# Gathers of the first expert table begin beside the products for q; each engine has its own list of steps

**Trace summary.** One profiled execution on the slowest core, in us unless ns is written; L12 is line 12 of the kernel. 1 busy time (PEld: TensorE's weight loads), 2 busy tenths in 40 slices (PEclk: granted clock), 3 DMA queues, 4 the chain that ended last, 5 costly groups with the idle time before them and its releaser, 6 DMA issues.

```text
span 3463.6 us, 41681 instructions
## 1 busy us (share of the span) xinstructions
PE 3060.5 (88%) x16774; PEld 2353.4 (68%) x16774; DVE 1954.7 (56%) x3223; ACT 1067.4 (31%) x1969; POOL 1263.4 (36%) x1169
## 2 busy tenths in 40 slices
PE   7999999987787787777787888899988999999999
PEld 6788889986333333333333334888888989999998
DVE  1798746455677767645444444655555545454453
ACT  1001234442111111120000002444445544556553
POOL 0543232223555555545555553222222322221121
PEclk9999999998999989998888898999999999999999
DMA  4344444447999999989999996322222334444444
GB/s 164 129 155 142 144 183 179 163 147 267 408 422 421 421 420 419 417 349 422 421 422 422 421 421 269 110 98 98 98 98 98 110 107 174 159 160 166 162 147 146
DMA packets 118848, 837.90 MB, mean 242 GB/s; under 512 B 12928, under 2 KB 14976, under 8 KB 17920
## 3 DMA queue, kind: packets, MB, share of 16 engines
q0 software_dynamic: 73728, 536.90, 37.6%
q1 hardware_dynamic: 40320, 287.33, 23.1%
q10 hardware_dynamic: 4608, 10.99, 0.9%
HBM read 833.08 MB, written 2.10 MB: 241 GB/s over the span
## 4 chain that ended last, share of the span: by engine, by line
PE 63%; DMA 22%; DVE 5%; ACT 4%; POOL 3%; issue 2%; ACTq 0%; DVEq 0%; POOLq 0%
PE ps L718 63%; DMA float_at<-v_tab,float_at 22%; DVE float_at L1849 2%; POOL float_at L2550 1%; ACT float32r_at L1312 1%; DVE float32r_at L1825 1%; POOL float_at L2561 1%; POOL float32r_at L2494 1%; DMA float_at<-x 0%; DVE float_at L2224 0%; POOL float_at L2582 0%; DVE float_at L2289 0%; ACT float_at L1650 0%; ACT L1687 0%; PE ps L734 0%
## 5 line engine op out<-in xcount | busy, mean ns | idle before, releaser
L718 PE MATMUL ps<-float_at 128*128 128x512 f32 (+6 forms) x6612 | 1817.1, 442 | 350.7 <-DMA float_at<-v_tab,float_at 252.2
L718 PEld LDWEIGHTS ps<-float_at 128*128 128x128 f32 (+2 forms) x6612 | 1109.7, 197 | 1020.4 <-issue 628.0
L718 PE MATMUL ps<-float32r_at 128*128 128x256 f32 (+1 forms) x9952 | 1322.5, 292 | 12.5 <-POOL float32r_at L2494 5.2
L718 PEld LDWEIGHTS ps<-float32r_at 128*128 128x128 f32 x9952 | 1248.9, 193 | 43.6 <-issue 23.7
L1825 DVE TENSOR_TENSOR float32r_at<-float_at,float32r_at 128x512 fp32r<-128x512 f32 x629 | 539.5, 888 | 564.4 <-ACT float32r_at L1312 564.0
L2224 DVE CUSTOM_DVE_ANT_0 float_at<-float_at 128x2048 f32<-128x2048 f32 x256 | 583.7, 2292 | 393.3 <-DMA float_at<-u_tab,float_at 387.1
L2481 POOL TENSOR_TENSOR float32r_at<-float_at,float32r_at 128x512 fp32r<-128x512 f32 x223 | 298.6, 1341 | 1129.2 <-ACT float32r_at L1312 1129.2
L1312 ACT ACTIVATE float32r_at<-float_at 128x512 fp32r<-128x512 f32 x852 | 480.5, 620 | 248.8 <-PE ps L718 248.8
L2561 POOL DMA_INDIRECT float_at<-v_tab,float_at x256 | 377.3, 1474 | 482.9 <-PE ps L718 462.2
L2550 POOL DMA_INDIRECT float_at<-u_tab,float_at x256 | 334.2, 1306 | 113.2 <-issue 76.4
L1849 DVE SCALAR_TENSOR_TENSOR float_at<-float_at 128x256 f32<-128x256 f32 (+4 forms) x574 | 282.8, 556 | 35.5 <-ACT float_at L1690 22.6
(11 more groups left out here) (224 smaller groups left out, 1199.9 us busy)
## 6 DMA issues: line engine op xcount, KB each, us to landing
float_at<-weights SPq DMA_DIRECT2D x272, 1024.0 KB, 4.8
float_at<-u_tab,float_at POOLq DMA_INDIRECT x256, 12.7
float_at<-v_tab,float_at POOLq DMA_INDIRECT x256, 12.5
float_at<-x ACTq DMA_DIRECT2D x2, 1024.0 KB, 16.9
float_at<-bcT ACTq DMA_DIRECT2D x8, 256.0 KB, 4.4
float_at<-x ACTq DMA_DIRECT2D x1, 2048.0 KB, 10.5
float_at<-rel_rev ACTq DMA_DIRECT2D x1, 2048.0 KB, 10.2
out<-float_at SPq DMA_DIRECT2D x8, 256.0 KB, 2.6
```

The costliest lines, as they stand in the source:

```text
L718: return te.matmul(out_, lhsT, rhs, start=start, stop=stop, skip_group_check=True)
```

**Starting point.**

- median of 3 executions: 3463.24 us (3462.65 to 3466.22)
- the profiled execution: 3464.93 us, span 3463.6 us
- busy, share of the span: TensorE 88%, VectorE 56%, GpSimd 36%, ScalarE 31%
- chain that ended last: TensorE 63%, DMA for rows of the second table 22%
- TensorE waiting for rows of the second table, 1080 to 2200 us: 209.4 us in 49 waits
- issue of a gather to its landing, median: 12.7 us (first table), 12.5 us (second)
- TensorE on blocks of q, 764.73 us on: 63.57 us for 532 products of 128x256, 48 to a block: 5.7 us a block
- data moved, 700 to 813 us (the blocks of q): 149 GB/s, VectorE busy 60.84 us, ScalarE 48.26 us

**Task.**

```python
def block(xb):                                   # 128 tokens
    q = (xb @ w_q).reshape(128, 8, 2, 128)
    s = jnp.einsum('thcd,hcnd->thcn', q, sub_keys)
    s_top, i_top = lax.top_k(s, 16)
    cand = s_top[:, :, 0, :, None] + s_top[:, :, 1, None, :]
    cand_idx = i_top[:, :, 0, :, None] * 128 + i_top[:, :, 1, None, :]
    ...
    best, pos = lax.top_k(cand, 16)
    expert = jnp.take_along_axis(cand_idx, pos, axis=-1)
    gates = jax.nn.softmax(best, axis=-1)
    u_sel = u_tab[expert]                        # first table
    v_sel = v_tab[expert]                        # second table
    act = jax.nn.gelu(jnp.einsum('td,thkd->thk', xb, u_sel))
    return jnp.einsum('thk,thkd->td', gates * act, v_sel)
```

**Change tried.** Four rows of the first table are gathered at fixed steps of the products for q, and 12 more behind the dot product that frees their buffer; those 12 dots are done there too. The second head's routing is done there as well. Thereafter the rows of the first table run four groups ahead of the second table's up to group 15, three up to 31, two up to 47, and then one; groups 16, 32 and 48 gather none of the first table. TensorE, ScalarE and VectorE each have a list of routing and tile steps of their own, with the steps of one head or tile a group or more apart between engines. The first half's tile steps are spread over groups 33 to 50.

```diff
+EARLY_ROWS = 12
+LEAD = [4 if n < 16 else 3 if n < 32 else 2 if n < 48 else 1 for n in range(64)]
+U_GROUPS = [[k for k in range(n + (LEAD[n - 1] if n else 4), min(64, n + 1 + LEAD[n]))] for n in range(64)]
 def plan_routing():
...
+    for j, i in enumerate((38, 50, 60, 76)):
+        put(i, "route", 0, 0, j)
+    for j, i in enumerate((100, 105, 113, 136)):
+        put(i, "route", 0, 1, j)
+    for j, i in enumerate((44, 54, 64, 73, 150, 170, 190, 210)):
+        put(i, "tokens", 0, 0, j)
+    for k in range(4):
+        put(88 + 2 * k, "fetch", 0, 0, k)
+    for k in range(EARLY_ROWS):
+        put(130 + 10 * k, "dot", 0, 0, k)
+        put(133 + 10 * k, "fetch", 0, 0, k + 4)
+    return due
...
+def plan_groups():
+    pe, act, act_late, dve = ([[] for _ in range(64)] for _ in range(4))
+    for r, (t, h) in enumerate((t, h) for t in range(2) for h in range(8) if t or h > 1):
+        pe[2 * r].append(("route", t, h, 0))
+        act_late[2 * r].append(("route", t, h, 0))
+        dve[2 * r + 1].append(("route", t, h, 1))
+        dve[2 * r + 2] += [("route", t, h, 2), ("route", t, h, 3)]
+        act[2 * r + 2].append(("route", t, h, 3))
+    for j in range(4):
+        n = 33 + j // 2
+        pe[n].append(("tile", 0, 0, j))
+        dve[n + 1].append(("tile", 0, 0, j))
+        act_late[n + 1].append(("tile", 0, 0, j))
+        dve[40 + j // 2].append(("tile", 0, 0, 5 + j))
+        act_late[40 + j // 2].append(("tile", 0, 0, 5 + j))
+        dve[43 + j].append(("low", 0, 0, j))
+        dve[47 + j].append(("tile", 0, 0, 9 + j))
+    pe[37].append(("tile", 0, 0, 4))
+    act_late[37].append(("tile", 0, 0, 4))
+    dve[38].append(("tile", 0, 0, 4))
+    act_late[38].append(("tile", 0, 0, 13))
+    return pe, act, act_late, dve
...
 # ScalarE
-            else:
-                se.wait_ge(gemm_done, DONE_AT[FIRST["a_in"] - 1])
...
-        coefficients(0)
+        for n in range(EARLY_ROWS // GRP):
+            coefficients(n)
         for n in range(NGROUP):
             t, g = group_of(n)
-            for step in ROUTE_GROUP[n]:
+            for step in ACT_GROUP[n]:
                 peer_step(*step)
-            if n + 1 < NGROUP:
-                coefficients(n + 1)
             if n == 0:
                 diagonals(0)
-            if n + 1 < NGROUP:
+            ahead = n + 1 < NGROUP and (n == 0 or U_GROUPS[n] != [n + 1])
+            if ahead:
                 diagonals(n + 1)
+            for k in [3] * (n == 0) + U_GROUPS[n]:
+                coefficients(k)
+            if n + 1 < NGROUP and not ahead:
+                diagonals(n + 1)
+            for step in ACT_LATE[n]:
+                peer_step(*step)
...
 # VectorE
         linear(FIRST["w_q"], PAIR["w_q"], 16, 16, None, route_tick)
-        u_dots(0)
+        for n in range(EARLY_ROWS // GRP):
+            coefficients(n)
         for n in range(NGROUP):
-            for step in ROUTE_GROUP[n]:
+            for step in DVE_GROUP[n]:
                 peer_step(*step)
-            if n + 1 < NGROUP:
-                u_dots(n + 1)
+            for k in [3] * (n == 0) + U_GROUPS[n]:
+                for i in range(GRP):
+                    u_dot(k, i)
+                coefficients(k)
...
 # GpSimd
+        def fetch_tick(n, s):
+            if (n, s) in ROUTE_DUE and ROUTE_DUE[n, s][0] == "fetch":
+                row = ROUTE_DUE[n, s][3]
+                u_gather(row // GRP, row % GRP)
+
-        ticks(FIRST["w_q"], 16)
-        u_gathers(0)
+        ticks(FIRST["w_q"], 16, fetch_tick)
         for n in range(NGROUP):
-            if n + 1 < NGROUP:
-                u_gathers(n + 1)
+            for k in U_GROUPS[n]:
+                for i in range(GRP):
+                    u_gather(k, i)
             v_gathers(n)
```

More of the change, by code:

```diff
@@ L189 @@
 BRANCH_DUE, BRANCH_REST = plan_branches()
+EARLY_ROWS = 12
+LEAD = [4 if n < 16 else 3 if n < 32 else 2 if n < 48 else 1 for n in range(64)]
+U_GROUPS = [[k for k in range(n + (LEAD[n - 1] if n else 4), min(64, n + 1 + LEAD[n]))] for n in range(64)]
 def plan_routing():
-    steps = [("route", 0, 0, j) for j in range(4)] + [("tokens", 0, 0, j) for j in range(8)]
-    steps += [("route", t, h, j) for t in range(2) for h in range(8) for j in range(4) if (t, h) != (0, 0)]
-    due, groups = {}, []
@@ L197, in plan_routing @@
[L197 to L208, removed]
@@ L209, in plan_routing, with put @@
-    assert not steps
-    return due, groups
-ROUTE_DUE, ROUTE_GROUP = plan_routing()
+    due = {}
+    def put(i, *step):
+        while (FIRST["w_q"] + i // 16, i % 16) in due:
+            i += 1
+        due[FIRST["w_q"] + i // 16, i % 16] = step
+    for j, i in enumerate((38, 50, 60, 76)):
[4 more added lines that the diff above has]
+        put(i, "tokens", 0, 0, j)
@@ new lines, in plan_routing @@
+    for k in range(4):
[4 more added lines that the diff above has]
+    return due
+ROUTE_DUE = plan_routing()
+def plan_groups():
[20 more added lines that the diff above has]
+    return pe, act, act_late, dve
@@ L216, in plan_cores @@
+PE_GROUP, ACT_GROUP, ACT_LATE, DVE_GROUP = plan_groups()
 def plan_cores(events, n_steps):
@@ L995, in peer_step @@
                 tokens(j)
-            else:
+            elif kind == "tile":
                 finish_tile(t, j)
@@ L1006, in tensor_program @@
             t, g = group_of(n)
-            for step in ROUTE_GROUP[n]:
+            for step in PE_GROUP[n]:
                 peer_step(*step)
@@ L1015, in tensor_program @@
                         te.wait_ge(htok_copied, 8)
+                        te.wait_ge(acc_free_act, FREED[PAIR["w_q"] + 7])
                 te.wait_ge(v_rows[i], 16 * (n + 1))
@@ L1532, in finish_tile @@
                               bias=Pm("eps_rms")).then_inc(tile_root, 1)
+            elif j == 13:
                 se.wait_ge(tile_r2, t + 1)
@@ L1597, in scalar_program @@
         se.dma_start(small_w, a_small).then_inc(small_loaded, 16)
-        for j in range(13):
+        for j in (0, 1, 2, 3, 4, 13, 5, 6, 7, 8):
             finish_tile(1, j)
@@ L2193, in finish_tile @@
                 last.then_inc(tile_scaled, 1)
-                if t == 0:
-                    tile_low(t, g)
             else:
@@ L2211, in peer_step @@
                 finish_tile(t, j)
+            elif kind == "low":
+                tile_low(t, j)
+            elif kind == "dot":
+                u_dot(j // GRP, j % GRP)
         def route_tick(n, s):
@@ L2215, in route_tick, with u_dot, coefficients @@
                 peer_step(*ROUTE_DUE[n, s])
-        def u_dots(n):
+        def u_dot(n, i):
             t, g = group_of(n)
[L2219 to L2226, removed]
+            k = g * GRP + i
+            if k == 0:
+                ve.wait_ge(htok_copied, 4 * t + 4)
+            ve.wait_ge(u_rows[i], 16 * (n + 1))
+            ve.tensor_tensor_reduce(out=u_buf[i], in0=u_buf[i], in1=h_tok[:, t, :], scale=1.0, scalar=0.0,
+                                    op0=ALU.mult, op1=ALU.add,
+                                    accum_out=dots[t][:, k:k + 1]).then_inc(u_dotted, 1)
+        def coefficients(n):
+            t, g = group_of(n)
             ks = slice(g * GRP, (g + 1) * GRP)
@@ L2540, in gpsimd_program, with u_gather @@
         rms(1)
-        def u_gathers(n):
+        def u_gather(n, i):
             t, g = group_of(n)
[L2545 to L2551, removed]
+            k = g * GRP + i
+            if i == 0:
+                ge.wait_ge(expert_done, 8 * t + g // 4 + 1)
+            if n:
+                ge.wait_ge(u_dotted, 4 * (n - 1) + i + 1)
+            ge.indirect_dma_start(out=u_buf[i], out_offset=None, in_=u_tab, in_offset=bass.IndirectOffsetOnAxis(
+                ap=expert[t][:, k:k + 1], axis=0)).then_inc(u_rows[i], 16)
         def v_gathers(n):
```

**Estimate beforehand.** The prediction took the DMA engines to bound the gather stage. Its terms, 19 + 8 + 3 - 6 = 24 us less, gave 3439 us, with 3422 to 3462 us for 8 times in 10.

**Effect.** New time over old: 0.9942, so faster.

The changed kernel takes 3445.3 us (median of 5, 3438.5 to 3449.1), the kernel before 3463.24 us: ratio 0.9942, 95% interval 0.9929 to 0.9954. That is 17.9 us less, faster by 0.6%. The profiled execution's span is 3437.9 us, near the lower end of the five.

The account below looks back on a forecast made before the run.

Parts of the forecast that it names:

- The lists by themselves buy little; what counts is rows moved out of the stage.: Gather stage: DMA needs 20.0 us a group, TensorE 13.7, so separate step lists gain little; moving 16 first-table rows out does.
- Three groups without the first table fall from 20.0 to 13.7 us each and save 19 us.: Gather stage, groups 16, 32 and 48: without first-table gathers each falls to TensorE's 13.7 us, 3 x 6.3 = 19 us less.
- Little changes at the start: 3 us are won there, against 6 us of delay in the products for q.: First product with a second-table row, after a 23.2 us hole: 3 us won; last blocks of q: 6 us delay.
- Of the 11 us lost at the change of token half 8 are won.: Gather stage, change of token half, DMA share 0.73 for 40 us: routing and tile steps apart from dots win 8 us.
- The 6 us of delay in the products for q come from dots beside the splits.: Last blocks of q: VectorE's dots and splits take 6.3 us a block against TensorE's 5.7; 6 us delay with second ranking.
- The danger that the queues wait for each other in every block: Products for q: VectorE, ScalarE and GpSimd queues wait mutually, some 40 us stall TensorE, about 3473 us; slower given 0.10.

**Why the prediction was right, and where its steps failed.**

The forecast was 3439 us, 24 us less than before; measured were 3445.3 us, 17.9 us less. Direction and rough size came out. But the forecast gave most of the gain to the rows moved out of the stage, and the runs give it to the lists: the start of the gather stage, counted as nearly free, takes back what the early rows win.

**The main cause.** Of the 17.9 us the separate lists of steps bring nearly all: with the lists alone, and the first table gathered as before, the kernel takes 3447.96 us, 14.8 us less than the kernel before. Two parts of them are measured. Tile steps a group or more apart between engines are worth 10.2 us: with those steps put back together in groups 32 to 38 the same kernel takes 3458.19 us. ScalarE's first diagonal matrices ahead of the second group's coefficients are worth 4.5 us, when that alone is changed in the kernel before (interval 0.7 to 7.3 us; that of the 10.2 is some 6 us either way, so that the two sum to 14.7 is partly luck). The mechanism of the larger part: VectorE reached a tile step in the same group in which TensorE and ScalarE had to make its input, and stood there for 42.7 us in all; the dots behind it freed no buffers, so GpSimd issued no gathers, and the DMA engines, which bound the stage, ran at a share of 0.73 for 40 us. The Trainium skill's page "PSUM — Partial Sum Buffer" (section Engine vs sequencer instructions) says that the queues of ScalarE, VectorE and GpSimd are strict FIFO; the trace agrees: VectorE waited 19.2 us for ScalarE, the dots behind it began only afterwards though their rows had landed, and GpSimd waited 15.0 us for the first of them.

**"The lists by themselves buy little; what counts is rows moved out of the stage."** This step failed. 16 rows did leave the stage, and 8.3 MB more had moved when it began, 20 us at its pace. But beside the lists they change the time by 2.7 us, which the intervals (ratios to before of 0.9929 to 0.9954 and 0.9939 to 0.9967) do not tell from nothing, and the end of the stage by 1.5 us. The next two steps say why.

**Three groups without the first table fall from 20.0 to 13.7 us each and save 19 us.** The term was right in mechanism and size: those groups fall to 14.2, 14.7 and 13.7 us, 17.4 us less than three of 20.0. Against the kernel with the lists alone the changed one gains 15.8 us over these three groups.

**Little changes at the start: 3 us are won there, against 6 us of delay in the products for q.** This is the term that was mis-sized: 3 us were to be lost in all, and 9.4 were. That is how far the changed kernel is behind the kernel before in groups 3 to 15. Against the kernel with the lists alone, which starts earlier, it is 14.5 us. With 17.4 us won by the light groups, some 10 at the change of token half and 9.4 lost at the start, the terms come to some 18 us, near the 17.9 measured. The first product with a row of the second table comes 5.8 us later, although the lists alone would have brought it 8.6 us forward, to 844.8 us. The forecast saw that gathers of the first table, each waiting for a dot, now stand ahead of the second table's. It did not see when VectorE comes to those four dots: it is busy with earlier dots until 834 us (21.00 of 21.00 us from 813 us on), and then waits for coefficients that ScalarE makes only behind its last copy of a product for q. So the first gather of the second table is issued at 850.3 us, against 833.7 before and 837.7 with the lists alone. With 8 early rows instead of 16 (3453.3 us in all) it comes as late, at 850.1 us: there VectorE has fewer dots to do but stands 15.4 us for the same coefficients. Gathering the second table first does not help: the hole moves by a group, and the time stays at 3444.7 us. Whether dots ahead of those coefficients would make the start cheaper, no run shows.

**Of the 11 us lost at the change of token half 8 are won.** It was right in kind and a little small: 10.2 us by the times.

**The 6 us of delay in the products for q come from dots beside the splits.** The size came out near, as the products end 4.7 us later, but by luck: while the dots run, from 789 us on, TensorE stops for VectorE's splits for 0.2 us only, and for 1.7 us just before. 3.1 us come from an earlier wait, for GpSimd at 735 us, of 6.3 us instead of 3.2, and the kernel with the lists alone has that one too. The danger that the queues wait for each other in every block did not come about.

**What the prediction did not see** is that the early rows need the lists. With early rows and one list for all engines the kernel takes 3481 us, 18.4 us more than before: VectorE runs ahead of TensorE and then waits 145.7 us, 12 us a head, for scores that TensorE makes only in the same group. The forecast took the two halves of the change as independent terms; they are not.

**What to carry to other kernels.**

Where DMA bounds a stage, look at which engine's instruction frees a buffer, and put nothing ahead of it in that engine's queue that another engine has yet to make: a step that waits belongs a group later in the queue of the engine that waits. Moving transfers out of such a stage pays less than their own time: a group lost four transfers of 2.50 us and became only some 6 us shorter, because TensorE then needed its 13.7 us, and what the transfers cost where they were moved to (here 14.5 us, against the lists alone) comes off that. The rule on queues holds at that place too: there it was the coefficients that stood ahead of the dots. Test the halves of a change one by one: here one half carried the gain, and the other alone was a loss.

**What the runs showed of the hardware.**

The gathers hold 420 to 422 GB/s with a DMA share of 1.01 for hundreds of microseconds. The Trainium skill's page "DMA: Bandwidth & Descriptors" (section Specifications) gives a fabric ceiling of 435 GB/s; this case stays 3% below it.

Where a dot on VectorE and a split on GpSimd overlapped, one of the two took longer. That happened five times beside the products for q of the changed kernel: three splits took 2.5 us instead of 1.3, and two dots 3.8 us instead of 2.3.

Five executions of the changed kernel took 3438.5 to 3449.1 us, and their order follows TensorE's mean granted clock, 0.950 for the shortest and 0.944 for the longest. That does not hold in every kernel: with eight early rows an execution of 3453.3 us had 0.947 and one of 3447.6 us 0.945. The 7.1 us that the profiled execution gains over the one before behind the gather stage lie in unchanged code; from 2140 to 3430 us the granted clock was 0.99 there against 0.97 before. Whether the clock makes up all of the 7.1 us is not shown. So a profiled span alone would have overstated this change: 25.7 us against 17.9 in the medians.
